# A float32 decoder trunk with eight routed experts on one core: experts in pairs, gather and scatter as split products, 512-column weight pieces, splitting six blocks ahead

## The diff under test

- Experts are worked in four pairs, unrolled instead of looped. The tokens' gather brings two experts' 256 columns at once, and scatter adds both experts' results in one bank.
- Gather and scatter are products of float32r parts: `hs` and the experts' results are split in a high and a low part, the one-hot matrices are used as they are, and the gate is multiplied into the results instead of the scatter matrix.
- Gate and up weights are fetched in pieces of 512 columns that serve two steps; two steps' products run side by side in two banks. The eleventh step stays alone.
- The split has eight stages, ScalarE and VectorE work six blocks ahead, VectorE subtracts two blocks in one instruction, and the ring has 12 slots.
- The gathers of the next pair come in two halves, one before the last gate and up of the pair, one after it.
- Small copies that marked the end of a subtraction are replaced by the subtraction's own signal, in the dense block and the cross-attention too. The final norm's weights are loaded after the last addition to `h`. Constants that only the first stages need lie where the added stages go, and the constants load in three pieces.

```diff
-SLOTS = 11
-JOBS_E = 6 * NJ
+SLOTS = 12
+NP = NE // 2
+JOBS_P = 12 * NJ
+NJ2 = (NJ + 1) // 2
 SLOT = 1024
 STAGES = 6
+STAGES_E = 8
-LAG = 4
+LAG, LAG_E = 4, 6
...
+    def pair():
+        out = []
+
+        def gu(d, jj):
+            out.extend(("expert_gu", d, jj, b) for b in range(blocks_gu(jj)))
+
+        def down(d, jj):
+            out.extend(("expert_down", d, j, k) for j in steps_of(jj) for k in range(2))
+
+        gu(0, 0)
+        for d in range(2):
+            for jj in range(1, NJ2):
+                gu(d, jj)
+                down(d, jj - 1)
+            if d == 0:
+                gu(1, 0)
+            down(d, NJ2 - 1)
         return out
...
+    vec = engine == "vector"
+    for d in range(2):
+        for jj in range(NJ2):
+            gu = no["gu", d, jj, blocks_gu(jj) - 1] + LAG_E
+            if jj:
+                turn = no["down", d, 2 * jj - 1, 1] + LAG_E - (0.3 if vec else 0.4)
+            elif d:
+                turn = no["down", 0, NJ - 1, 1] + LAG_E - (0.3 if vec else 0.4)
+            else:
+                turn = gu + (0.8 if vec else 0.6)
+            for j in steps_of(jj):
+                x = 0.05 * (j % 2)
+                items += [(gu - 0.4 + x, "gated", (d, j))] if vec else [(gu - 0.5 + x, "silu", (d, j))]
+                items.append((turn + x, "hidden", (d, j)))
+        out = no["down", d, NJ - 1, 1] + LAG_E - (0.2 if vec else 0.5)
+        items += [(out + 0.1 * n, "result", (d, n)) for n in range(2)]
+    last_gu, last_turn = no["gu", 1, NJ2 - 1, 3] + LAG_E, no["down", 1, NJ - 2, 1] + LAG_E
+    if vec:
+        items += [(last_gu - 0.2, "gathered", (0,)), (last_turn + 0.2, "gathered", (1,))]
+        items += [(JOBS_P + no["gu", 0, 0, 7] + LAG_E + 0.1 * i, "scattered", (i,)) for i in range(4)]
+    else:
+        items += [(20.5, "scatter_matrix", ()), (last_gu - 0.3, "gathered", (0,)), (last_turn + 0.5, "gathered", (1,))]
...
+        hs_hi = sb("hs_hi", TT, D, dt=F32R)
+        hs_lo = nc.alloc_sbuf_tensor_at("hs_lo", [P, TT, D], F32R, offset=hs_at)
+        ye_lo = sb("ye_lo", 2, D, dt=F32R)
...
             body(0, True, False)
-            with eng.Fori(1, NE - 1) as e:
-                body(e, False, False)
-            body(NE - 1, False, True)
+            for p in range(1, NP - 1):
+                body(p, False, False)
+            body(NP - 1, False, True)
...
-            def expert_source(i, e):
-                k = expert_jobs[i]
-                one = isinstance(e, int)
-                if k[0] == "expert_gu":
-                    w = a["w_expert_gu"][0].rearrange("e (k p) (g f) -> p e k g f", p=P, g=2)
-                    kk, f = slice(2 * k[2], 2 * k[2] + 2), slice(256 * k[1], 256 * k[1] + 256)
-                    return w[:, e, kk, :, f] if one else w[:, bass.ds(e, 1), kk, :, f].rearrange("p e k g f -> p (e k) g f")
-                w = a["w_expert_down"][0].rearrange("e (j k p) n -> p e j k n", p=P, k=2)
-                return w[:, e, k[1], k[2]] if one else w[:, bass.ds(e, 1), k[1], k[2]]
+            def expert_source(i, p):
+                name, d, j, k = expert_jobs[i]
+                e = p * 2 + d
+                if name == "expert_gu":
+                    w = a["w_expert_gu"][0, e].rearrange("(k p) (g f) -> p k g f", p=P, g=2)
+                    if len(steps_of(j)) == 2:
+                        return w[:, k, :, 512 * j:512 * j + 512]
+                    return w[:, 2 * k:2 * k + 2, :, 512 * j:512 * j + 256]
+                return a["w_expert_down"][0, e].rearrange("(j k p) n -> p j k n", p=P, k=2)[:, j, k]
...
+                for p in range(NP):
+                    for i in range(SLOTS if p == 0 else 0, JOBS_P):
+                        split(p, i - SLOTS)
+                        start_load(sync, BASE + i, expert_source(i, p))
...
+                def gather(p, ph):
 
                     for i in range(2):
-                        bk = claim("xg", r, i, e=e)
-                        for x in range(4):
-                            ch = 4 * i + x
+                        bk = claim("xg", r, ph, i, e=p)
+                        for x in range(2):
+                            ch = 4 * ph + 2 * i + x
                             for t in range(TT):
-                                mm = nc.tensor.matmul(bk[:, x * P:(x + 1) * P], hs[:, t, ch * P:(ch + 1) * P],
-                                                      sel[:, bass.ds(e * 256 + t * P, P)], start=(t == 0), stop=(t == 1))
-                        done(mm, "xg", r, i)
-
-                def gate_up(e, step):
-                    bk = claim("egu", r, step, e=e)
-                    for kq in range(4):
-                        i = ejob_no["expert_gu", step, kq]
-                        w, w_rest = (x.rearrange("p (k n) -> p k n", k=2) for x in split_block(e * JOBS_E + (first + i), i))
-                        for k in range(2):
-                            kk = 2 * kq + k
-                            mm = product3(bk, x_hi[:, kk, 0:P], x_lo[:, kk, 0:P], w[:, k, :], w_rest[:, k, :],
-                                          kk == 0, kk == KC - 1)
-                        if kq < 3:
+                                for part in (hs_hi, hs_lo):
+                                    mm = nc.tensor.matmul(bk[:, x * 256:(x + 1) * 256], part[:, t, ch * P:(ch + 1) * P],
+                                                          sel[:, bass.ds(p * 512 + t * 256, 256)],
+                                                          start=(t == 0 and part is hs_hi), stop=(t == 1 and part is hs_lo),
+                                                          skip_group_check=True)
+                        done(mm, "xg", r, ph, i)
...
+                def gate_up(p, d, jj):
+
+                    ds_ = slice(d * P, (d + 1) * P)
+                    steps = steps_of(jj)
+                    banks = [claim("egu", r, d, j, e=p) for j in steps]
+                    for b in range(blocks_gu(jj)):
+                        if jj == 0 and d == 0 and b in (0, 4):
+                            gathered(p, b // 4)
+                        w, w_rest = block_of(p, "expert_gu", d, jj, b)
+                        for x in range(2):
+                            kk = b if len(steps) == 2 else 2 * b + x
+                            if len(steps) == 2:
+                                bk = banks[x].rearrange("p (g f) -> p g f", g=2)
+                                wx, wx_rest = (y.rearrange("p (g x f) -> p g x f", g=2, x=2)[:, :, x] for y in (w, w_rest))
+                            else:
+                                bk, wx, wx_rest = banks[0], w[:, 512 * x:512 * x + 512], w_rest[:, 512 * x:512 * x + 512]
+                            mm = product3(bk, x_hi[:, kk, ds_], x_lo[:, kk, ds_], wx, wx_rest, kk == 0, kk == KC - 1)
+                            if kk == KC - 1:
+                                done(mm, "egu", r, d, steps[x if len(steps) == 2 else 0])
...
+                            pe.wait_ge(s["hT_hi"], p * (2 * NJ) + (rows + d * NJ + j + 1))
+                            wait_taken(pe, "ehT", r, d, j, e=p)
...
+                def scatter(p):
+
+                    pe.wait_ge(s["sc_ready"], p + (1 + r * NP))
+                    pe.wait_ge(s["ye_hi_ready"], p * 4 + (4 + 4 * NP * r))
+                    for d in range(2):
+                        for n in range(2):
+                            wait_taken(pe, "ey", r, d, n, e=p)
                     for i in range(4):
                         t, n = i // 2, i % 2
-                        bk = claim("eo", r, i, e=e)
-                        mm = nc.tensor.matmul(bk, sc_cur[:, t * P:(t + 1) * P], ye[:, 512 * n:512 * n + 512],
-                                              start=True, stop=True)
+                        bk = claim("eo", r, i, e=p)
+                        for d in range(2):
+                            for part in (ye_hi, ye_lo):
+                                mm = nc.tensor.matmul(bk, sc_cur[:, d, t * P:(t + 1) * P], part[:, d, 512 * n:512 * n + 512],
+                                                      start=(d == 0 and part is ye_hi), stop=(d == 1 and part is ye_lo),
+                                                      skip_group_check=True)
                         done(mm, "eo", r, i)
...
+                def pair(p, last):
+
+                    turn(p, 0, 0)
+                    for jj in range(1, NJ2):
+                        gate_up(p, 0, jj)
+                        downs(p, 0, jj - 1)
+                        turn(p, 0, jj)
+                    gate_up(p, 1, 0)
+                    downs(p, 0, NJ2 - 1)
+                    turn(p, 1, 0)
+                    for jj in range(1, NJ2):
+                        if jj == NJ2 - 1 and not last:
+                            gather(p + 1, 0)
+                        gate_up(p, 1, jj)
+                        downs(p, 1, jj - 1)
+                        turn(p, 1, jj)
                     if not last:
-                        gather(e + 1)
-                    turn(e, NJ - 1)
```

(208 more changed lines are left out.)

248 lines of the change are left out of this document (124 added, 124 removed).

## What the kernel has to compute

```python
D_MODEL, SEQ, D_FF, N_EXPERTS, TOP_K = 1024, 256, 2816, 8, 2

def swiglu(x, w_gu, w_down):
    gate, up = jnp.split(x @ w_gu, 2, axis=-1)
    return (jax.nn.silu(gate) * up) @ w_down

def moe_swiglu(x, w_router, w_gu, w_down):
    t = x.reshape(bsz * seq, d)
    logits = (t @ w_router).astype(F32)
    top_logits, top_idx = lax.top_k(logits, TOP_K)
    top_w = jax.nn.softmax(top_logits, axis=-1)
    gates = jnp.sum(jax.nn.one_hot(top_idx, N_EXPERTS, dtype=F32) * top_w[..., None], axis=1)
    out = jnp.zeros_like(t)
    for e in range(N_EXPERTS):
        out = out + gates[:, e:e + 1] * swiglu(t, w_gu[e], w_down[e])
    return out.reshape(bsz, seq, d)

for i in range(DEPTH):
    ...
    hn = rms_norm(h, ffn_norm_w[i])
    h = h + (swiglu(hn, ...) if i % 2 == 0 else moe_swiglu(hn, ...))
return rms_norm(h, final_norm_w)
```

## Baseline

| what | value |
|---|---|
| time, median of three (lowest to highest) | 1646.45 us (1644.67 to 1647.3) |
| profiled execution: its time, its span | 1642.15 us, 1640.3 us |
| TensorE busy, VectorE busy, ScalarE busy | 95%, 69%, 53% of the span |
| chain that ended last: TensorE's share | 90% |
| DMA read | 382 MB, 234 GB/s over the span |

### Profiler output for the unedited kernel

One profiled execution on the slowest core, in us unless ns is written; L12 is line 12 of the kernel. 1 busy time (PEld: TensorE's weight loads), 2 busy tenths in 40 slices (PEclk: granted clock), 3 DMA queues, 4 the chain that ended last, 5 costly groups with the idle time before them and its releaser, 6 DMA issues.

```text
span 1640.3 us, 23078 instructions
## 1 busy us (share of the span) xinstructions
PE 1551.9 (95%) x6945; PEld 1202.2 (73%) x6945; DVE 1124.7 (69%) x1530; ACT 868.2 (53%) x1246; POOL 56.3 (3%) x70
## 2 busy tenths in 40 slices
PE   7997998899998999998799999999999999999995
PEld 6665575688886667575678788787878878788784
DVE  5936233557543925232599899998998999988994
ACT  4223233544443114233377677776777777677773
POOL 0000000085000000000000000000000000000000
PEclk9999999999999999999899999999999999999998
DMA  8421442465651421442299999999999999999992
GB/s 284 156 90 52 157 167 77 144 198 184 191 172 62 155 102 52 154 154 81 86 321 373 313 367 317 360 371 314 367 309 367 369 309 367 311 368 367 323 369 88
DMA packets 288253, 384.21 MB, mean 234 GB/s; under 512 B 25498, under 2 KB 231066, under 8 KB 288026
## 3 DMA queue, kind: packets, MB, share of 16 engines
q1 hardware_dynamic: 283430, 381.87, 68.9%
q10 hardware_dynamic: 4724, 1.23, 0.3%
HBM read 381.98 MB, written 1.05 MB: 234 GB/s over the span
## 4 chain that ended last, share of the span: by engine, by line
PE 90%; DVE 4%; ACT 3%; issue 1%; SPq 1%; DMA 1%; ACTq 0%; DVEq 0%
PE ps L746 20%; PE ps L748 20%; PE ps L747 20%; PE ps L774 8%; PE ps L788 7%; PE ps L806 3%; PE ps L1166 2%; PE ps L1216 2%; PE ps L1205 1%; PE ps L1049 1%; PE ps L1032 1%; DVE w_lo L2133 1%; DMA ring<-in_w_in 1%; PE ps L867 1%; ACT w_hi L1565 1%
## 5 line engine op out<-in xcount | busy, mean ns | idle before, releaser
L2133 DVE TENSOR_TENSOR w_lo<-ring,w_hi 128x1024 fp32r<-128x1024 f32 x528 | 626.5, 1221 | 68.7 <-ACT w_hi L1565 68.7
L1565 ACT CAST w_hi<-ring 128x1024 fp32r<-128x1024 f32 x528 | 520.0, 1050 | 11.6 <-PE ps L748 11.4
L746 PE MATMUL ps<-w_hi,x_hi 128*128 128x512 f32 x944 | 381.4, 404 | 6.9 <-DVE x_lo L1641 5.4
L748 PE MATMUL ps<-w_lo,x_hi 128*128 128x512 f32 x944 | 369.9, 392 | 0.0
L747 PE MATMUL ps<-w_hi,x_lo 128*128 128x512 f32 x880 | 343.7, 391 | 0.0
L746 PEld LDWEIGHTS ps<-w_hi,x_hi 128*128 128x128 f32 x944 | 178.2, 189 | 45.1 <-issue 9.4
L748 PEld LDWEIGHTS ps<-w_lo,x_hi 128*128 128x128 f32 x944 | 177.7, 188 | 39.3
L747 PEld LDWEIGHTS ps<-w_hi,x_lo 128*128 128x128 f32 x880 | 166.4, 189 | 34.0 <-issue 1.7
L746 PE MATMUL ps<-w_hi,h_hi 128*128 128x512 f32 x440 | 173.8, 395 | 5.0 <-DVE h_lo L2126 5.0
L748 PE MATMUL ps<-w_lo,h_hi 128*128 128x512 f32 x440 | 172.6, 392 | 0.0
L747 PE MATMUL ps<-w_hi,h_lo 128*128 128x512 f32 x440 | 172.4, 392 | 0.0
(11 more groups left out here) (269 smaller groups left out, 1761.0 us busy)
## 6 DMA issues: line engine op xcount, KB each, us to landing
ring<-in_w_expert_gu SPq DMA_DIRECT2D x704, 256.0 KB, 5.9
ring<-in_w_expert_down SPq DMA_DIRECT2D x176, 512.0 KB, 7.4
ring<-in_w_in SPq DMA_DIRECT2D x44, 512.0 KB, 5.4
ring<-in_w_dense_gu SPq DMA_DIRECT2D x88, 256.0 KB, 3.1
ring<-in_w_cross_kv SPq DMA_DIRECT2D x32, 512.0 KB, 4.3
ring<-in_w_dense_down SPq DMA_DIRECT2D x22, 512.0 KB, 4.5
ring<-in_w_out SPq DMA_DIRECT2D x16, 512.0 KB, 3.8
ring<-in_w_cross_q SPq DMA_DIRECT2D x16, 512.0 KB, 3.5
```

Of the source, the lines that this page charges most:

```text
L746: nc.tensor.matmul(dst, x, w, start=first, stop=False, skip_group_check=True)
L748: return nc.tensor.matmul(dst, x, w_rest, start=False, stop=last, skip_group_check=True)
L1565: nc.scalar.copy(w_hi[:, i % STAGES, :], slot_of(BASE + i)).then_inc(s["hi_ready"], 1)
L2133: v.tensor_tensor(w_lo[:, i % STAGES, :], slot_of(BASE + i), w_hi[:, i % STAGES, :].bitcast(F32), ALU.subtract).then_inc(s["lo_ready"], 1)
```

## On the chip

The edit saved 0.52% of the run time.

The kernel after takes 1637.16 us (median of 12 runs, 1630.48 to 1640.72) against 1645.47 us before (12 runs): ratio 0.9948, 95% interval 0.9934 to 0.9962. It is 0.5% faster, 8.3 us; 24 us were forecast, and 1637.16 lies 1.2 us above the range of 1609 to 1636.

What follows compares the result with a forecast made beforehand. TensorE, busy 99.65 of 100 us, was taken to set the expert stage's pace. From 1646.45 us, 26.8 for gather and scatter and 2.5 for stalls go, 5 for the ends come: about 1622 us, range 1609 to 1636.

Steps and rivals of the forecast that it cites:

- less TensorE work in gather and scatter: Expert stage: gather 3.65 us and scatter 3.64 per pair, 29.2 us for four pairs instead of 56.0, saving 26.8.
- the sum: Whole kernel: 1646.45 - 26.8 (gather and scatter) - 2.5 (stall) + 5 (ends) = about 1622 us.
- the wait of 0.35 us for the low hidden part: At each expert's end: this stall should vanish behind the new second gather, 2.5 us for seven.
- way to lose: Expert stage: longer VectorE instructions and reserveless DMA stall TensorE some 4 us per expert, about 1655 us; slower given 0.06.
- The ends: Expert stage's start and end: token split, first transposes, last results' split and late final weights cost some 5 us.
- Splitting further ahead buys nothing by itself: Weight split in the expert stage: no gain from working further ahead, as no wait on it shows.

Runs made afterwards that it cites:

- both reorderings: Kernel after, with VectorE's additions to `h` and the pair's last low hidden part each moved ahead of a double subtraction: 1623.54 us, ratio 0.9891.
- the other three runs: Additions alone moved, on the kernel after: 1626.75 us; on top of both reorderings, float32 gather and scatter: 1650.65, two pairs of blocks subtracted ahead: 1624.55.

## Afterwards

### Why the forecast was too low

The forecast said 1622 us (1609 to 1636) for a kernel that took 1645.47 us before; 1637.16 us was measured, ratio 0.9948 (0.9934 to 0.9962).

**What made it faster: less TensorE work in gather and scatter. This held.** The forecast took TensorE as the engine that sets the pace of the expert stage, and sums in float32r parts as cheaper than float32 sums: 3.65 and 3.64 us per pair of experts instead of 7.14 and 6.86. The gather of a pair measured 3.74 us, and its scatter 3.68. With both as float32 products again and the two waits below repaired, the kernel took 27.1 us more, 1650.65 against 1623.54 us, and was slower than before, although every other part of the change was in it.

**Why it was not more: two waits at each border of pairs, which the sum did not have. This is the step that failed.** The forecast said that the wait of 0.35 us for the low hidden part would vanish behind the new second gather, and its sum had no other wait at the border. The wait grew to 0.90 us (1.05 by the distance of starts), since VectorE's list has a double subtraction of 2.28 us ahead of that small operation. A larger one is new: the scatter now comes just before the transposes of the next pair, both use the same two banks, and the four additions that free them stood behind another double subtraction. TensorE idled 1.96 us, and its next six products stood some 0.43 us apart instead of 0.23, with a granted clock of 0.66 between 1040 and 1045 us. Before, 5.9 us of gate and up lay between scatter and transposes. The Trainium skill, on its page "PSUM — Partial Sum Buffer", section "Engine vs sequencer instructions", says that "ScalarE/VectorE/GpSimdE queues are strict FIFO"; the trace agrees: the scatter's first bank was full when that subtraction began at 1036.93 us (its four products had started from 1035.38 to 1036.07 us), and the additions began at 1039.14, with the subtraction's end.

Moving only the additions ahead of the subtraction gave 1626.75 us, ratio 0.9898 (0.9881 to 0.9915) against 0.9948. With the low hidden part ahead too, the period of a pair fell from 197.26 to 193.73 us; 7.4 us less than the old 200.71, as the forecast had it, would be 193.3. That is 10.6 us for three borders, of the some 16 us that were missing (24.5 forecast, 8.6 by the ratio).

**The forecast's way to lose had a part of this.** It named the longer VectorE instructions and a DMA without reserve as what would make TensorE wait, some 4 us per expert. The DMA kept up: from one gather to the gather two experts later it moved 345 GB/s before, 352 after and 357 with both reorderings, and in the profiles of the three no wait of TensorE from 860 to 1590 us ends with a DMA. The length of the subtraction mattered mostly where a small operation that TensorE waits for stood behind it; on the subtraction itself TensorE waited once at the start of the expert stage, 2.08 us, and 0.43 us at a border when both orders were changed.

**The ends were sized at 5 us and cost about 10 in the profiled executions.** From the router's first product to the first gate product it took 26.96 us instead of 22.05 (802.93 to 829.89, and 800.02 to 822.07): the token split takes 2.27 us ahead of the first gather, and 32 small products for the gates, 3.5 us in all, stand ahead of its second half. The forecast had listed the split, and not these products. Then two blocks were worked off, TensorE waited 2.08 us for the next pair's low part, and eight products at 0.43 us lost 1.6 more. The end, from the last addition to the span's end, grew from 13.59 to 14.83 us, with a wait of VectorE for the final weights. That is some 5 us more than the sum had. With two pairs of blocks prepared ahead the wait was gone, and from the first gate product to the next pair's gather 1.56 us were won (172.85 us against 174.41), but the total did not show it, 1624.55 against 1623.54 us: in that execution the second gather and the first gate products ran at half clock, as they also did in the run that moved only the additions.

**Ahead of the experts the profiled kernel after lost 2.91 us more, which the forecast did not have either.** It reached the router's first product at 802.93 us, the kernel before at 800.02, with a granted clock between 100 and 200 us of 0.93 instead of 0.98. With both reorderings, which change nothing up to there, it was 800.00 us, at 0.98; the profiles of the other three runs show 802.25 to 802.77. So the new kernel can lose this or not, and whether the change has a part in it stays open.

**Splitting further ahead buys nothing by itself: this was not tested alone, and nothing contradicts it.** With gather and scatter as float32 products again, all the rest of the change, splitting further ahead with it, brought no gain: 1650.65 us against 1643.37 before on the same chip.

### What to carry to other kernels

When a change moves work of TensorE next to other work, ask at each new border which operation frees the banks that come next, and what stands ahead of it in its engine's list. Put short operations that free a bank or end a split ahead of a long preparation that is only needed later; here the reordering of four additions was worth as much as the whole change had brought (a ratio of 0.9898 instead of 0.9948). A saved matmul is worth its full time only if no new wait comes with it, so count the borders, not only the rows that get shorter.

### What the runs showed of the hardware

A wait of about 2 us can cost more than itself. At the first border of pairs, 1.96 us of idle time were followed by six products at some 0.43 us (1.28 us more), while a wait of 0.90 us at 1021 us left the granted clock at 1.00. But it isn't constant: at the start of the expert stage a wait of 2.08 us was followed by a clock of 0.66 in the kernel after, and one of 2.09 us by a clock of 1.00 in the kernel with both reorderings. The stretch of the kernel after:

```profile
835.00:840.00 5.00, 5.00 (x15) 3.93 (x16) 5.00 (x3) 3.45 (x4) 0.00 (x0) 0.66 0.76 252
```

The Trainium skill, "TensorE: Matmul & The Clock Gate", section "What's actually happening", calls the number of products that run at the slow clock while the engine warms up "run-variable"; the traces agree: behind waits of 1.96 and 1.95 us at the first two borders, six and eight products stood 0.43 us apart. The runs fit it: the 12 runs of the kernel after lie between 1630.48 us, at a mean granted clock of 0.975, and 1640.72, at 0.972.
